# A hybrid decoder layer with 32 experts: the last scatter moved ahead of a branch, one weight tile read in four pieces

## The diff under test

Two things. The `w2` tile 5 of couple `PREV` is read in four pieces of 1024 columns instead of two of 2048, for each of the two experts, and `down` waits for each piece; with that its steps go in plain order. The four `into_tokens` calls of the last scatter stand in a function that is written twice: once inside a new `If(n_more < 1)` that comes first, and once at the end of the old `If(n_more > 0)`.

```diff
         late_full = {at: sem("late_full%d_%d_%d" % at) for at in
-                     [(PAIRS - 1, 3, 1), (PAIRS - 2, 4, 1), (PAIRS - 2, 5, 1), (PAIRS - 1, 4, 1), (PAIRS - 1, 5, 1), (PAIRS - 1, 5, 2)]}
+                     [(PAIRS - 1, 3, 1), (PAIRS - 2, 4, 1), (PAIRS - 2, 5, 1), (PAIRS - 2, 5, 2), (PAIRS - 2, 5, 3), (PAIRS - 1, 4, 1), (PAIRS - 1, 5, 1), (PAIRS - 1, 5, 2)]}
...
         HALF_CUTS = (0, 2048, 4096)
-        CUTS = {(LAST, 3): HALF_CUTS, (PREV, 4): HALF_CUTS, (PREV, 5): HALF_CUTS, (LAST, 4): HALF_CUTS,
+        QUARTER_CUTS = (0, 1024, 2048, 3072, 4096)
+        CUTS = {(LAST, 3): HALF_CUTS, (PREV, 4): HALF_CUTS, (PREV, 5): QUARTER_CUTS, (LAST, 4): HALF_CUTS,
                 (LAST, 5): (0, 2048, 3072, 4096)}
...
-                if len(cuts) == 4 or i == 0:
+                if len(cuts) > 3 or i == 0:
                     steps = [(j, nb) for j in range(4) for nb in range(2)]
                 else:
                     steps = [(0, 0), (0, 1), (1, 0), (1, 1), (2, 0), (3, 0), (2, 1), (3, 1)]
...
             last_body()
+            def last_scatter():
+
+                for k, n in enumerate(Y_ORDER):
+                    if k % 2 == 0:
+                        pe.wait_ge(yg_ready, k // 2 + 3)
+                    into_tokens(n)
+
             n_more = pe.value_load(lists_i[0:1, 0:1], min_val=0, max_val=MAX_MORE_PAIRS)
+            with pe.If(n_more < 1):
+                pe.wait_ge(st_ready, PAIRS + 1)
+                last_scatter()
             with pe.If(n_more > 0):
                 pe.wait_ge(ysb_ready, 2 * PAIRS)
                 gather(PAIRS)
                 with pe.Fori(0, n_more) as r:
                     body(r + PAIRS, copies=0)
-            pe.wait_ge(st_ready, n_more + (PAIRS + 1))
-            for k, n in enumerate(Y_ORDER):
-                if k % 2 == 0:
-                    pe.wait_ge(yg_ready, k // 2 + 3)
-                into_tokens(n)
+                pe.wait_ge(st_ready, n_more + (PAIRS + 1))
+                last_scatter()
```

## What the kernel has to compute

```python
def expert_block(args):                       # one expert's tokens
    xb, e = args
    hm = xb @ w1[e] + b1[e]                   # w1[e]: 1024 x 2048
    glu = jnp.minimum(hm[:, :D_FF], SWIGLU_LIMIT)
    lin = jnp.clip(hm[:, D_FF:], -SWIGLU_LIMIT, SWIGLU_LIMIT)
    act = glu * jax.nn.sigmoid(SWIGLU_ALPHA * glu) * (lin + 1.0)
    return act @ w2[e] + b2[e]                # w2[e]: 1024 x 1024
...
x = x + gate_f * sum over the 4 experts of gates * expert output
return rms_norm(x, final_norm_w)
```

## Baseline

| what | us |
|---|---|
| median of 3 runs | 1245.4 |
| lowest and highest | 1243.31, 1251.05 |
| profiled execution, its own time | 1247.31 |
| span of its profile | 1245.5 |
| TensorE (PE) busy | 1134.8 (91%) |
| VectorE (DVE) busy | 395.9 (32%) |
| mean granted clock of TensorE, share of full | 0.972 |
| HBM read over the span | 463.93 MB at 375 GB/s |

### One profiled run, no edit

The page is one execution under the profiler, slowest core; times in us unless marked ns, Lnnn a source line. Parts: engine busy times, 40 slices in busy tenths (PEclk is TensorE's granted clock), DMA queues, the critical chain, the costliest instruction groups (busy, mean ns, idle before and its releaser), DMA issues.

```text
span 1245.5 us, 14387 instructions
## 1 busy us (share of the span) xinstructions
PE 1134.8 (91%) x5725; PEld 588.2 (47%) x5725; DVE 395.9 (32%) x834; ACT 194.2 (16%) x417; POOL 15.9 (1%) x29
## 2 busy tenths in 40 slices
PE   7999999999998998989897989898898989897996
PEld 4877899888433342434242433334343334242432
DVE  6486783534522130303030303213030303030433
ACT  3125323003111010101020101101010101020102
POOL 0020000000000000000000000000000000000000
PEclk9989999999998999999999999999999999999998
DMA  9895653785989999999999999999999999999994
GB/s 360 316 326 193 221 169 102 270 326 214 370 363 431 416 433 431 430 430 431 433 430 431 430 430 432 431 431 430 429 432 432 430 432 429 430 431 430 423 425 161
DMA packets 69912, 467.01 MB, mean 375 GB/s; under 512 B 8404, under 2 KB 33288, under 8 KB 43896
## 3 DMA queue, kind: packets, MB, share of 16 engines
q1 hardware_dynamic: 67232, 460.11, 89.4%
q0 software_dynamic: 1616, 6.23, 1.4%
q10 hardware_dynamic: 1032, 0.23, 0.1%
HBM read 463.93 MB, written 2.62 MB: 375 GB/s over the span
## 4 chain that ended last, share of the span: by engine, by line
PE 70%; DMA 27%; DVE 1%; issue 1%; SPq 1%; ACT 1%; DVEq 0%; ACTq 0%
DMA raw_ring<-in_w_mlp_dram 26%; PE ps L1868 21%; PE ps L1890 16%; PE ps L1592 8%; PE ps L1850 5%; PE ps L1844 3%; PE ps L1900 2%; PE ps L1737 2%; PE ps L1603 2%; PE ps L1747 2%; PE ps L1690 1%; PE ps L1588 1%; DMA raw_ring<-in_w_ada_dram 1%; PE ps L1532 1%; PE ps L1527 1%
## 5 line engine op out<-in xcount | busy, mean ns | idle before, releaser
L1868 PE MATMUL ps<-raw_b,xs 128*64 128x512 f32 x992 | 343.8, 624 | 57.4 <-DMA raw_ring<-in_w_mlp_dram 29.0
L1868 PE MATMUL ps<-raw_ring,xs 128*64 128x512 f32 x1040 | 356.1, 619 | 24.1 <-DMA raw_ring<-in_w_mlp_dram 23.0
L1868 PEld LDWEIGHTS ps<-raw_b,xs 128*64 128x64 f32 x992 | 110.7, 143 | 278.4 <-issue 238.7
L1370 DVE COPY hs_lin<-ps 128x512 f32<-128x512 f32 x16 | 11.1, 691 | 541.6 <-PE ps L1868 541.6
L1868 PEld LDWEIGHTS ps<-raw_ring,xs 128*64 128x64 f32 x1040 | 115.2, 142 | 107.9 <-issue 107.8
L1890 PE MATMUL ps<-raw_b,act 128*64 128x512 f32 x528 | 120.7, 595 | 0.7 <-DMA raw_ring<-in_w_mlp_dram 0.7
L1890 PE MATMUL ps<-raw_ring,act 128*64 128x512 f32 x496 | 113.6, 595 | 0.0
L1592 PE MATMUL ps<-hT,raw_ring 128*128 128x256 f32 x480 | 105.5, 380 | 0.0
L1592 PEld LDWEIGHTS ps<-hT,raw_ring 128*128 128x128 f32 x480 | 90.7, 190 | 13.2 <-issue 1.3
L815 ACT ACTIVATE h<-ps 128x512 f32<-128x512 f32 x16 | 9.6, 597 | 489.1 <-PE ps L1868 489.1
L1890 PEld LDWEIGHTS ps<-raw_b,act 128*64 128x64 f32 x528 | 37.4, 137 | 71.7 <-issue 70.0
(11 more groups left out here) (313 smaller groups left out, 885.2 us busy)
## 6 DMA issues: line engine op xcount, KB each, us to landing
raw_b<-in_w_mlp_dram SPq DMA_DIRECT2D x90, 2048.0 KB, 16.6
raw_ring<-in_w_mlp_dram SPq DMA_DIRECT2D x89, 2048.0 KB, 16.9
raw_ring<-in_w_ada_dram SPq DMA_DIRECT2D x24, 1024.0 KB, 8.9
raw_ring<-in_w_in_dram SPq DMA_DIRECT2D x20, 1024.0 KB, 7.8
raw_ring<-in_w_mlp_dram SPq DMA_DIRECT2D x14, 1024.0 KB, 12.2
raw_b<-in_w_mlp_dram SPq DMA_DIRECT2D x8, 1024.0 KB, 15.2
raw_ring<-in_w_out_dram SPq DMA_DIRECT2D x4, 1024.0 KB, 8.4
raw_ring<-in_w_proj_a_dram SPq DMA_DIRECT2D x2, 1024.0 KB, 10.7
```

The costliest lines, as they stand in the source:

```text
L1868: last = mm(ps[64 * ab:64 * ab + 64, nb, :], xs[:, 2 * i + j, SLOTS * ab:SLOTS * ab + SLOTS], expert_slot(slot_of(g, i, ab))[:, 2 * FF * j ...
```

## Timing with the edit

The edit hardly moved the run time (-0.38%).

| | before | after |
|---|---|---|
| median of 10 runs each, us | 1245.66 | 1241.5 |
| lowest and highest | 1242.98, 1251.05 | 1239.39, 1242.94 |
| profiled execution, its own time | 1247.31 | 1240.69 |
| span of its profile | 1245.5 | 1238.9 |

The ratio is 0.9962, with a 95% interval of 0.995 to 0.9974: 4.2 us faster by the medians, small but clear of the noise.

What follows compares the result with a forecast made beforehand. The prediction took weight transfers as the bound up to 1206.16 us, then TensorE, then the tail. Savings of 0.7 + 0.9 + 0.3 + 1.0 = 2.9 us from 1245.4 gave 1242.5 us, range 1239.5 to 1246.

Steps and rivals of the forecast that it cites:

- the branch as the larger of its two places: At the last scatter: the jump and code fetch were the larger term, about 1.5 us, with another 0.41 us inside the scatter.
- The quarters: At the cut `w2` tile: four pieces remove TensorE's 0.73 us wait at its half, counted as 0.7 us.
- no later tile shows a wait, so I count the full 0.7 us: After the cut tile: TensorE waited for no later tile, so removing the wait at its half should save all 0.7 us.
- The pause: Ahead of the last scatter: about 1.5 of 2.29 us go to register read, jump and fetch; 0.9 us saved.
- The register read and the test stay: Ahead of the last scatter: these two keep costing; only jump and fetch move behind it, saving 0.9 of 1.5 us.
- The gap inside the scatter: Inside the last scatter: 0.41 us was lost, of which moving the jump and fetch behind it saves 0.3 us.
- The clock: In the last scatter: a shorter pause probably keeps the clock high, saving 1.5 us at two chances in three, counted 1.0.
- The slower side: Four smaller transfers stretch the stream, last tiles come late, register read and test still cost, clock falls anyway: 1247 us.
- A path "without a gap" up to the last `down`: After 1206.16 us: TensorE bounds the kernel without a gap up to the last `down`, then the tail does.

## Afterwards

### Why the time fell by 4.2 us, and what the prediction had wrong

The main cause: the last scatter stood behind a taken branch whose body, a whole loop for surplus couples, is long, so TensorE had to wait for its instructions to be fetched, twice, and the pause also lowered its clock. Moved ahead of that body, it runs at once. With this half of the change alone the kernel took 1241.6 us against 1246.09, and with both halves 1241.5 against 1245.66. With the scatter left behind the branch but the body cut down to one wait, pause, gap, low clock and the two instruction packets all went, and the stretch from the last `down` to the end took 12.43 us (one run), against 16.72 before and 12.48 with the change. With the register sum in the wait made a constant, the pause stayed at 1.97 us, so the register was not it. The changed kernel still jumps and still fetches two blocks, but it does so behind the scatter, when TensorE has nothing left to run. The Trainium skill, page "Runtime: NRT & Kernel Launch", section "Instruction fetch mechanics", has instructions come in blocks of 16 KiB and says "Branching breaks sequential prefetch."; the traces agree: two packets of together 0.03 MB where the jump is long, none where it is short.

The prediction named 1242.5 us in the likeliest case; measured were 1241.5. The direction, and the branch as the larger of its two places, were right. Its terms were off, and their errors in part cancelled (2.9 us forecast, 4.2 measured), so that the time came this near is in part luck; the range, 1239.5 to 1246, was also wide against the change.

- **The quarters, counted at 0.7 us: nothing.** The step that failed is "no later tile shows a wait, so I count the full 0.7 us". That TensorE did not wait at the last tile meant only that it came late enough. With the pause taken away it came earlier and waited there: 1.18 us in the changed kernel, 1.04 with the quarters alone. Counted from the first matmul of the last couple to its last one, kernels with two and with four pieces took the same time within about 0.2 us wherever the stream of weights was equally far ahead (64.72 and 65.03 us against 64.65 and 64.84; 63.41 against 63.33). The exception was a loss: the kernel with the quarters alone took 64.25 us against 63.41. The finer pieces also slowed the stream itself, which the prediction had kept for its slower side: the cut tile landed 9.84 us after the tile before it in four kernels with two pieces, and 9.99, 9.99, 10.40 and 11.07 us after it in four kernels with quarters. With the quarters alone the ratio to the kernel before was 1.0006 (0.9991 to 1.0022).
- **The pause, counted at 0.9 of 1.5 us: 2.25 us.** Two steps failed. "The register read and the test stay" took them for a cost; they still stand there, and TensorE pauses 0.02 us, so they must be done while queued matmuls run (in the kernel before, the first instruction packet already went 0.7 us ahead of the end of `down`). And 0.8 us were left for the gating, as in the scatter of the couple before; but here the gating of the first half starts 0.8 us before `down` ends, and the first two calls need that half only.
- **The gap inside the scatter, counted at 0.3 of 0.41 us: 1.26 us.** The trace before showed 0.41 us idle only because the matmuls ahead of it ran slowly and filled the rest. In a run whose clock stayed full the second fetch made the same eight matmuls take 4.95 us instead of 3.69.
- **The clock, counted at 1.0 us (1.5 at two chances in three): 0.6 to 0.7 us.** It was taken from 2.37 + 2.87 against 3.70 us, which books part of the fetch as clock. The scatter took 5.67 and 5.54 us with fetch and low clock, 4.95 with the fetch alone. Where VectorE held the scatter back 2.92 us and none of its code had to be fetched, the low clock cost 1.70 us: two delays that overlap don't add up. That a shorter pause keeps the clock was right.
- **The slower side, 1247 us**, wanted the stream stretched, the last tiles late and the branch as dear as before. The stretched stream and the wait at the last tile did come, but in the changed kernel they took back only about what the quarters had saved, and the branch cost nothing.
- **A path "without a gap" up to the last `down`**: TensorE also stood 0.80 us ahead of the scatter of the couple before, for VectorE's gating. It stood 0.79 us there in the changed kernel, so this changed nothing.

What stays open: why finer pieces slowed the stream by 0.15 us in one run and by 1.23 us in another, and the full split of the 1.98 us inside the scatter, since the 4.95 us with a full clock was seen in one run. A run without the last tile's load, which would free the quarters of the stream, wasn't tried.

### What to carry to other kernels

Put the common case of a rare branch in front of its long body, on the path that falls through; look at the instruction queue in the DMA view before blaming the register or the test. A pause that is removed ahead of a saturated stream is given back at the next tile unless TensorE has slack there, and a missing wait in the trace is not a measure of that slack. Cutting a transfer finer can also slow the stream: compare when the whole tile has landed. Where a pause is followed by slow matmuls and a gap, take each from a run that has it alone; the gap in the timeline is only what is left after the slow matmuls.

### What the runs showed of the hardware

- Behind the jump over the surplus loop, 2.3 to 2.9 us passed from the start of each 16 KB instruction packet to the matmul that needed it (before: about 1228.1 to 1231.05 and 1231.55 to 1233.84). The second packet went only once the scatter ran, 0.5 to 0.6 us after its first matmul, and the matmuls behind it started 2.8 to 2.95 us after the first one, at either clock.
- The same 4 MB of weights, in transfers of 1 MB (two pieces) or 0.5 MB (four) each, landed over 9.84 us in four runs out of four, and over 9.99 to 11.07 us in the four with the finer pieces.
- The granted clock fell from 1.00 to 0.50 (1.2 GHz) after pauses of 2.29, 2.64 and 2.92 us, within about 1 us after the restart, and stayed at 1.00 after pauses of 1.97 and 2.20 us. The Trainium skill, page "TensorE: Matmul & The Clock Gate", Part 1, gives 1.2 GHz as the clock of an idle TensorE; the traces agree, with 0.50 as the lower level. The pause of 2.92 us was one that VectorE made, so no jump is needed for it.
